# Tile 1's 1/rms from rows, weights cast once, and a one-tile lag in the second phase of a gated-recurrence layer

### What is the reference?

```python
h = rmsnorm(x, norm_g)
xa, ga, xb, gb, ma, mb = jnp.split(h @ w_in, split_points, axis=-1)   # 1024,1024,512,512,1024,1024
xa = causal_depthwise_conv(xa, conv_w, conv_b)                        # 4 taps
ya = rg_lru(xa, ...) * jax.nn.silu(ga)          # a, u from two block matmuls; h_t = a_t h_{t-1} + u_t
yb = multiscale_pool(xb, pool_w, pool_scale) * jax.nn.silu(gb)
merged = jax.nn.sigmoid(ma) * (ya @ w_proj_lru) + jax.nn.sigmoid(mb) * (yb @ w_proj_pool)
x = x + merged @ w_out                                                # second phase from here
gate = jax.nn.sigmoid(rmsnorm(x, ple_norm_g) @ w_ple_gate)
x = x + gate * (p @ w_ple_proj)
return rmsnorm(x, final_g)      # rmsnorm(x, g) = x * rsqrt(mean(x*x) + 1e-6) * g
```

### What does the change do?

In the second phase the norm's vector is multiplied into the gate weights while they are cast on ScalarE, and 1/rms becomes the scale of the tanh, so that the transposes take a plain bf16 copy of x and VectorE's norm product goes. The gate follows its tile after one step instead of two, the transposes stand between the two halves of the gate, and the final scale of t-2 stands ahead of the gate's products of t-1 on VectorE. GpSimd's order is kept; its first 1/rms is computed with a factor of 4 inside, which halves the result for the tanh. In the first phase tile 1's sums of squares come from four row loads squared with an accumulator, spread by scaled identities and a matmul; its norms go to steps 5 to 7; the square roots stand at the head of ScalarE's odd steps; the scan's product and the norms stand between the taps. Projection weights are cast once and stored from SBUF, w_out is cast in eight pieces.

```diff
...
@@ -38,7 +39,7 @@
-        return [(1, k) for k in {6: (0, 1, 2, 3), 7: (4, 5, 6, 7)}.get(s, ())]
+        return [(1, k) for k in {5: (0, 1), 6: (2, 3, 4), 7: (5, 6, 7)}.get(s, ())]
...
@@ -336,18 +350,27 @@
+                def load_pg(k):
+
+                    if k >= 2:
+                        e.wait_ge(a_wpg, k - 1)
+                    e.dma_start(out=stage[k % 2][:], in_=w_pg_d[:, k]).then_inc(d_st[k % 2], 16)
...
+                    if q == 0:
+                        load_rows1(0, 1, xin[:], d_xin)
+                        load_rows1(1, 1, xalt, d_xalt)
+                    if q == 1:
+                        load_rows1(2, 2, x23, d_x23)
+                    if q in (1, 2, 3, 4):
+                        load_x1(2 * q - 2)
+                        load_x1(2 * q - 1)
...
@@ -357,28 +380,31 @@
-                    if 16 <= n + 2 < NQ:
+                    if 0 <= n < 8:
+                        store_wp(n)
+                    if 8 <= n + 2 < NQ:
                         load_wp(n + 2)
...
@@ -388,6 +414,8 @@
+                e.wait_ge(a_wpg, 8)
+                e.dma_start(out=fg[:], in_=fg_d.partition_broadcast(128)).then_inc(d_st[1], 16)
...
@@ -426,16 +454,20 @@
-                def cast_proj(i):
-                    e.dma_start(out=scr_wp[2 * i:2 * i + 2, :, 0:8, :], in_=w_pl_d[2 * i:2 * i + 2]).then_inc(d_scrp, 16)
-                    e.dma_start(out=scr_wp[2 * i:2 * i + 2, :, 8:12, :], in_=w_pp_d[2 * i:2 * i + 2]).then_inc(d_scrp, 16)
-
-                def rstd(src, dst, a_sem, a_n, p_sem, i, n):
+                def cast_weights(i):
+
+                    if i < 8:
+                        e.dma_start(out=scr_wout[:, i], in_=w_out_d[:, i]).then_inc(d_scrw, 16)
+                    else:
+                        e.dma_start(out=scr_wpe, in_=w_pe_d).then_inc(d_scrw, 16)
+
+                def rstd(src, dst, a_sem, a_n, p_sem, i, n, w=1.0):
                     e.wait_ge(a_sem, a_n)
-                    e.tensor_scalar(out=dst, in0=src, scalar1=1.0 / D, scalar2=EPS, op0=ALU.mult,
+                    e.tensor_scalar(out=dst, in0=src, scalar1=w / D, scalar2=w * EPS, op0=ALU.mult,
                                     op1=ALU.add).then_inc(p_sem, 1)
                     e.wait_ge(p_sem, 2 * i + 1)
                     e.tensor_tensor(out=dst, in0=dst, in1=col(MH).broadcast_to([128, n]), op=ALU.pow).then_inc(p_sem, 1)
...
@@ -477,20 +509,12 @@
-                    if 19 <= q < 23:
-                        cast_proj(q - 19)
-                    if q == 26:
-                        e.dma_start(out=scr_wout, in_=w_out_d).then_inc(d_scrw, 16)
-                    if q == 28:
-                        e.dma_start(out=scr_wpe, in_=w_pe_d).then_inc(d_scrw, 16)
-                    if q == 30:
-                        e.dma_start(out=scr_wpg, in_=w_pg_d).then_inc(d_scrw, 16)
...
+                    if q == 4:
+                        rstd(stat1[:, 0, 1, :], stat1[:, 1, 1, :], a_s1, 4, p_s1, 0, 4)
...
@@ -500,6 +524,10 @@
+                    if 9 <= q < 17:
+                        load_wp(q - 9)
+                    if q >= 20 and q % 2 == 0 and (q - 20) // 2 < 9:
+                        cast_weights((q - 20) // 2)
...
@@ -535,16 +563,6 @@
-                    if 1 <= q <= 4:
-                        for k in range(2 * q - 2, 2 * q):
-                            if k == 1:
-                                e.wait_ge(a_s1, 2)
-                                e.tensor_tensor(out=sq1[:, 3, :], in0=sq1[:, 0, :], in1=sq1[:, 1, :], op=ALU.add).then_inc(p_s1, 1)
...
@@ -565,7 +583,7 @@
                 for t in range(NU + 2):
                     if t < NU:
-                        rstd(stat2[:, 0, t:t + 1], stat2[:, 1, t:t + 1], a_s2, t + 1, p_r2, t, 1)
+                        rstd(stat2[:, 0, t:t + 1], stat2[:, 1, t:t + 1], a_s2, t + 1, p_r2, t, 1, 4.0)
                     if t >= 2:
                         rstd(stat2[:, 2, t - 2:t - 1], stat2[:, 3, t - 2:t - 1], a_s3, t - 1, p_r3, t - 2, 1)
...
@@ -603,8 +621,8 @@
-                        e.wait_ge(p_s1, 7)
-                        e.matmul(bank[:], lhsT=ones[:], rhs=sq1[:, 3, :], start=True, stop=True).then_inc(full, 1)
+                        e.wait_ge(v_s0, 11)
+                        e.matmul(bank[:], lhsT=ones[:], rhs=thb[:], start=True, stop=True).then_inc(full, 1)
...
@@ -652,11 +670,11 @@
-                for t in range(NU + 2):
+                for t in range(NU + 1):
...
@@ -665,18 +683,17 @@
-                    if t >= 2:
-                        i = t - 2
-                        b = i % 3
-                        if i == 0:
-                            e.wait_ge(d_wpg, 16)
-                            e.wait_ge(d_wpe, 16)
-                        for h in range(2):
+                    for h in range(2):
+                        if t >= 1:
+                            i = t - 1
+                            b = i % 3
                             bank, full = claim2(e, "g%d" % h, i)
                             if h == 0:
                                 e.wait_ge(a_t2, i + 1)
+                                if i == 0:
+                                    e.wait_ge(a_wpg, 8)
                             for k in range(8):
-                                ins = e.matmul(bank[:], lhsT=x1nT[b][:, k, :], rhs=w_pg[:, k, h * 512:(h + 1) * 512],
+                                ins = e.matmul(bank[:], lhsT=x1T[b][:, k, :], rhs=w_pg[:, k, h * 512:(h + 1) * 512],
                                                start=(k == 0), stop=(k == 7))
                             ins.then_inc(full, 1)
...
@@ -686,14 +703,13 @@
-                    if 1 <= t <= NU:
-                        i = t - 1
-                        e.wait_ge(v_n2, i + 1)
-                        if i >= 2:
-                            e.wait_ge(a_t2, i - 1)
-                        for k in range(8):
-                            ins = e.transpose(tp[i % 2][:, k, :], x1n[i % 3][:, k * 128:(k + 1) * 128], ident[:])
-                        ins.then_inc(pe_t2, 1)
+                        if h == 0 and t < NU:
+                            e.wait_ge(a_x1, 2 * t + 2)
+                            if t >= 2:
+                                e.wait_ge(a_t2, t - 1)
+                            for k in range(8):
+                                ins = e.transpose(tp[t % 2][:, k, :], x1b[t % 3][:, k * 128:(k + 1) * 128], ident[:])
+                            ins.then_inc(pe_t2, 1)
...
@@ -701,36 +717,50 @@
+                def square_rows1(b):
+                    if b == 0:
+                        e.wait_ge(d_xin, 16)
+                        src = xin[:]
+                    elif b == 1:
+                        e.wait_ge(d_xalt, 16)
+                        src = xalt
+                    else:
+                        e.wait_ge(d_x23, 16)
+                        src = x23[:, b - 2, :]
+                    e.activation(out=src, in_=src, func=AF.Square, accum_out=stat1[:, 0, 1, b:b + 1]).then_inc(a_s1, 1)
...
+                def transposed(i):
+
+                    e.wait_ge(pe_t2, i + 1)
+                    if i >= 3:
+                        u = use2["g1", i - 3]
+                        e.wait_ge(full2[u % NB2], u // NB2 + 1)
+                    e.activation(out=x1T[i % 3][:], in_=tp[i % 2][:], func=AF.Copy).then_inc(a_t2, 1)
...
-                e.wait_ge(d_cst, 16)
-                e.activation(out=cst[:, TMP:TMP + 8], in_=cst[:, LAM:LAM + 8], func=AF.Exp, scale=-1.0).then_inc(a_sp, 1)
-                e.wait_ge(a_sp, 1)
-                e.activation(out=cst[:, TMP:TMP + 8], in_=cst[:, TMP:TMP + 8], func=AF.Ln, bias=1.0).then_inc(a_sp, 1)
+                e.wait_ge(v_zero, 1)
+                e.activation(out=stat2[:, 3, 0:1], in_=cst[:, EP:EP + 1], func=AF.Exp).then_inc(a_sp, 1)
                 for k in range(8):
                     e.wait_ge(d_xc[k], 16)
                     if k >= 3:
                         e.wait_ge(v_s0, max(k - 3, 1))
                     e.activation(out=be[k % 3][:], in_=x0[:, k, :], func=AF.Square).then_inc(a_s0, 1)
...
@@ -746,6 +776,11 @@
+                    if q % 2 == 1 and 3 <= q <= NQ + 1:
+                        for i in (q - 3, q - 2):
+                            e.wait_ge(p_cl, i + 1)
+                            e.activation(out=be[i % 3][:], in_=be[i % 3][:], func=AF.Sqrt, scale=-1.0,
+                                         bias=1.0).then_inc(a_sq, 1)
...
@@ -757,12 +792,9 @@
-                        spread_rms(1)
-                    if q % 2 == 1 and 3 <= q <= NQ + 1:
-                        for i in (q - 3, q - 2):
-                            e.wait_ge(p_cl, i + 1)
-                            e.activation(out=be[i % 3][:], in_=be[i % 3][:], func=AF.Sqrt, scale=-1.0,
-                                         bias=1.0).then_inc(a_sq, 1)
+                        bank = filled1(e, "rb", 1)
+                        e.wait_ge(v_h, 8)
+                        e.activation(out=rbc[:], in_=bank[:], func=AF.Copy).then_inc(a_rb, 1)
...
@@ -811,42 +845,47 @@
```

(168 more changed lines are left out.)

70 lines of the change are left out of this document (24 added, 46 removed).

### Where does the old version spend its time?

How to read it: one execution, slowest core, us unless ns; L and a number is a source line. 1 busy time by engine, 2 the same in 40 slices (tenths; PEclk the granted TensorE clock), 3 DMA queues, 4 the chain that set the end, 5 groups by cost and what they waited for, 6 DMA issues and landing times.

```text
span 1142.2 us, 19177 instructions; the slowest of 8 cores (1114.5 to 1142.2 us)
## 1 busy us (share of the span) xinstructions
PE 1053.8 (92%) x4900; PEld 474.7 (42%) x4900; DVE 885.0 (77%) x1171; ACT 704.0 (62%) x1129; POOL 401.0 (35%) x671
## 2 busy tenths in 40 slices
PE   3767899998899899999999999999999999999993
PEld 0223344443344334444444444444444444444441
DVE  4789989778779688997898898878425777777774
ACT  3877876656677476767776676766213555555553
POOL 3655644434433233342342242232002333333331
PEclk9978889998999989999999999999999999999997
DMA  8944874298377921432331221111662555555541
GB/s 147 194 106 96 111 171 110 47 136 148 85 95 170 167 60 47 127 115 66 111 113 55 65 84 38 57 38 56 201 232 88 164 163 177 164 161 166 174 135 75
DMA packets 68987, 134.61 MB, mean 118 GB/s; under 512 B 7552, under 2 KB 31232, under 8 KB 68480
## 3 DMA queue, kind: packets, MB, share of 16 engines
q1 hardware_dynamic: 49232, 104.35, 28.9%
q0 software_dynamic: 17776, 27.40, 17.7%
q10 hardware_dynamic: 1872, 1.62, 0.8%
HBM read 135.57 MB, written 33.04 MB: 148 GB/s over the span
## 4 chain that ended last, share of the span: by engine, by line
PE 56%; DVE 14%; issue 10%; DMA 9%; ACT 7%; POOL 3%; DVEq 1%; ACTq 0%; POOLq 0%; SPq 0%
PE ps L580 49%; DMA xin<-x 4%; DVE th L1035 3%; DVE xr L1026 3%; ACT junk L849 3%; DVE xr L1038 2%; PE qs L665 2%; DMA xT<-xT 2%; POOL stat L438 2%; DVE bx L878 2%; POOL stat L441 1%; PE qs L679 1%; DMA wp<-scr_wp 1%; DMA w_m_sb<-xT 1%; PE ps L615 1%
## 5 line engine op out<-in xcount | busy, mean ns | idle before, releaser
L580 PE MATMUL ps<-hT,w_f_sb 128*128 128x512 bf16 x1528 | 379.6, 395 | 14.0 <-ACT ba L772 9.5
L580 PEld LDWEIGHTS ps<-hT,w_f_sb 128*128 128x128 bf16 x1528 | 154.2, 101 | 209.8 <-issue 47.0
L580 PE MATMUL ps<-hT,w_m_sb 128*128 128x512 bf16 x1024 | 233.2, 381 | 0.0
L878 DVE SCALAR_TENSOR_TENSOR bx<-xs,cst,bx 128x512 f32<-128x512 f32 x192 | 186.8, 973 | 52.4 <-ACT bx L757 41.0
L580 PEld LDWEIGHTS ps<-hT,w_m_sb 128*128 128x128 bf16 x1024 | 100.7, 98 | 122.7 <-issue 6.4
L526 POOL TENSOR_SCALAR be<-be 128x512 f32<-128x512 f32 x64 | 63.2, 988 | 193.4 <-ACT be L790 192.2
L580 PE MATMUL ps<-x,wp 128*128 128x512 bf16 x512 | 121.8, 381 | 2.3 <-DMA wp<-scr_wp 2.3
L679 PE MATMUL qs<-w_pg_sb,x1nT 128*128 128x512 bf16 x512 | 120.9, 379 | 2.6 <-ACT x1nT L837 2.6
L665 PE MATMUL qs<-w_out_sb,mI 128*128 128x512 bf16 x512 | 115.5, 379 | 0.1
L754 ACT ACTIVATE xs<-ps 128x512 f32<-128x512 f32 x64 | 38.0, 594 | 105.9 <-PE ps L580 99.6
L438 POOL TENSOR_SCALAR stat<-stat 128x1 f32<-128x1 f32 (+1 forms) x70 | 37.5, 536 | 170.9 <-ACT x1n L842 137.6
(11 more groups left out here) (111 smaller groups left out, 1703.5 us busy)
## 6 DMA issues: line engine op xcount, KB each, us to landing
wp<-scr_wp SPq DMA_DIRECT2D x48, 384.0 KB, 3.8
xr<-x SPq DMA_DIRECT2D x32, 512.0 KB, 4.0
y<-xr SPq DMA_DIRECT2D x32, 512.0 KB, 2.6
xT<-xT SPq DMA_DIRECT2D x48, 256.0 KB, 5.1
xin<-x SPq DMA_DIRECT2D x22, 512.0 KB, 5.8
m_scr<-mT SPq DMA_DIRECT2D x64, 128.0 KB, 2.0
mI<-m_scr SPq DMA_DIRECT2D x16, 512.0 KB, 5.1
w_f_sb<-w_in POOLq DMA_DIRECT2D x24, 256.0 KB, 14.7
```

Source lines behind the costliest of these rows:

```text
L580: ins = e.matmul(bank[:], lhsT=w[:, k, :], rhs=src[:, k, :], start=(k == 0), stop=(k == nk - 1))
L878: e.scalar_tensor_tensor(out=y[:], in0=xs[q % 2][:, i:i + T], scalar=col(CW + i * 8 + q % 8), in1=y[:], op0=ALU.mult, op1=ALU.add).then_in ...
```

### What were the times without the change?

| what | value |
|---|---|
| time, median of 3 runs | 1145.96 us (1137.38 to 1146.27) |
| the profiled execution's own time | 1143.69 us |
| its span, slowest core (3); fastest core (0) | 1142.2 us; 1114.5 us |
| busy: TensorE, VectorE, ScalarE, GpSimd | 1053.8, 885.0, 704.0, 401.0 us |

### What was predicted before the run?

The prediction took a second-phase loop of waits through ScalarE, GpSimd and VectorE, 10.75 us a tile against TensorE's 8.3, as the bound: 1146 - 16 (gains) + 74 (loop) = 1204 us, range 1180 to 1226.

### Faster or slower?

The edit cost 2.7% of the run time.

| | before | after |
|---|---|---|
| time, median | 1144.45 us (1137.38 to 1146.27, 4 runs) | 1172.77 us (1172.49 to 1175.99, 4 runs) |
| ratio | | 1.0273, 95% interval 1.0237 to 1.0309: slower |
| spans of the eight cores | 1114.5 to 1142.2 us | 1164.1 to 1171.3 us |
| second phase, first to last matmul, every core | 267.5 to 267.9 us | 313.6 to 313.8 us |
| first matmul of the second phase | 831.0 to 858.4 us | 832.4 to 839.6 us |

A forecast was written before the change was run, and what follows sets the result against it.

The forecast's parts named there:

- The loop: Second phase: chain of waits through ScalarE, GpSimd and VectorE, 10.75 us a tile against 8.28; 74 us more over 30 tiles.
- The gains elsewhere: Outside the loop: tile-1 sum 5.6 us, tail 2.6, earlier start and fewer casting transfers 8; about 16 us.
- An earlier start: Kernel's start: with fewer casting transfers, an estimated gain of 8 us together.
- TensorE's wait of 5.6 us: First phase: the tile-1 sum that came from GpSimd goes, a gain of 5.6 us.
- Fewer casting transfers: Weight casting: with an earlier start, an estimated gain of 8 us together.
- Norms and the scan's product spread between the taps: Steady middle of phase 1: TensorE is full there, so the spread taps bring nothing.
- the tail: End of the kernel: a gain of 2.6 us.
- The way to the other side: Second phase: GpSimd's second 1/rms and casts overlap, TensorE's 8.3 us stays the bound; near 1130 us; faster by over 1%: 0.08.

### Why the forecast had the way right and the size wrong

**Main cause.** The change made the second phase 46 us longer (267.6 to 313.6 us from its first to its last matmul) by closing a loop of waits over GpSimd, VectorE and ScalarE that is longer than TensorE's work on a tile. GpSimd does the first 1/rms of tile t before the final one of t-2; VectorE does the final scale of t-2 before the gate passes of t-1; ScalarE does the final square of t-1 before the casts and the square of t+1. So each tile's square waits for the one before it, once around: 9.87 us a tile, where TensorE needs 8.22. With the two 1/rms swapped on GpSimd, and nothing else, the second phase took 264.9 us and the kernel 1116.3 to 1118.0 us, 1.75% under the kernel before; with the final scale moved behind the gate passes instead, the phase took 267.4 us. The one-tile lag and the new bf16 copies are in both and make it no longer than the 267.6 us before.

**The loop, right in its members, too long in its size.** The forecast named these members and summed 10.75 us. This size is the step that failed: 74 us were forecast for the loop, and the second phase grew by 46 us. Member by member, from the timeline of one tile of the changed kernel (core 1):

| member | forecast, us | measured, us |
|---|---|---|
| square to the end of the first 1/rms (1047.10 to 1049.29) | 2.77 | 2.19 |
| second 1/rms (to 1050.27) | 1.40 | 0.98 |
| final scale (to 1051.58) | 1.29 | 1.31 |
| gate passes (to 1054.87) | 2.93 | 3.29 |
| final square (to 1055.92) | 1.16 | 1.05 |
| two casts (to 1056.96) | 1.20 | 1.04 |
| sum | 10.75 | 9.86 |

1.0 us of the error is in the two 1/rms. Each is a multiply-add and a power on GpSimd, and their cost was taken from a stretch of the kernel before in which the multiply-add ran beside VectorE: 0.75 us there, 0.19 in the changed kernel, where VectorE stands still meanwhile. The gate passes went the other way by 0.36 us. An excess of 1.6 us a tile instead of 2.5 is 48 us over 30 tiles instead of 74.

**The gains elsewhere, forecast at 16 us.** On the slowest core the second phase began 18.8 us earlier and the end took 1.9 us more, a gain of 16.9 us. That the sum was near is luck, as its parts were not.
- An earlier start was to be part of 8 us. The first head starts at 25.9 to 27.4 us after and at 25.4 to 28.0 before, and TensorE's first long wait is 17.0 us after and 16.9 before: nothing.
- TensorE's wait of 5.6 us for tile 1's sums of squares from GpSimd was to go. It is gone, but the row loads that replaced the sum put another load behind them: ScalarE stood 10.45 us for the first rows of tile 2, and step 5 (ScalarE's first copy of its head) started at 75 us instead of 66.5. With that one load issued two steps earlier step 5 started at 62.9 to 65.1 us, the second phase began at 817.6 to 825.4 us instead of 832.4 to 839.6, and the kernel took 1160.75 us. Of these 14 us on the slowest core up to 6 can be the difference between executions: with the second phase alone edited, it began at 827.2 to 833.7.
- Fewer casting transfers were to be the rest of the 8 us. They gave more than everything else: with the old casting put back, the slowest core began its second phase at 860.5 us instead of 839.6, and the kernel took 1193.8 us. In the kernel before, ScalarE waited 37.1 us for rows between 200 and 420 us (core 3); in the changed one 5.6 us:

```profile
ACT xin L708 <- DMA xin<-x: 37.1, 5, 13.0
```

```profile
ACT xin L724 <- DMA xin<-x: 5.6, 3, 3.2
```

- Norms and the scan's product spread between the taps were to bring nothing. They cost a little: with the old order of VectorE put back step 8 started at 102.2 to 104.0 us instead of 109.2 to 110.1, as, by the timeline, tile 1's norms were done before the taps and not between and behind them. That lead was lost again by step 12. The second phase then began 4 to 10 us earlier on the slowest core (829.3 us against 833.7 and 839.6 in two executions with the new order), and what made that is open.
- 2.6 us were forecast at the tail, from TensorE's last waits for the transposed tile. These waits are gone, and with the two 1/rms swapped the second phase is 2.7 us shorter than in the kernel before (264.9 against 267.6), about the forecast gain, but nothing of it shows in the changed kernel, where the loop sets the pace. From the last matmul to the end it is 18.1 us after and 16.2 before.

**The way to the other side** that was named, that GpSimd's second 1/rms and the casts overlap so far that TensorE's 8.3 us a tile stays the bound, did not come about in the changed kernel. TensorE became the bound when one of the two orders was turned round, and then not by overlap but because the loop was open.

### What carries over to other kernels?

With in-order engines, follow one tile's result from engine to engine until the walk is back where it began one tile later, and add up that loop; it bounds the stage although no engine in it is full. An engine that is 30% busy, as GpSimd was here, can set the pace by the order of two short calls; here it helped to put first what feeds the older tile. And when transfers are added, look which load stands behind them, and which engine's list waits for that load.

### What did the hardware show that was not expected?

GpSimd's 128x1 multiply-add, the first half of a 1/rms, has no fixed cost. In the kernel before, core 3, two of them beside VectorE:

```profile
1091.50 0.69 DVE L1038 SCALAR_TENSOR_TENSOR xr<-th,xr 128x512 f32<-128x512 f32 x1
1091.73 0.51 POOL L438 TENSOR_SCALAR stat<-stat 128x1 f32<-128x1 f32 x1 [4.27 <-ACT x1n L842]
...
1093.06 1.28 DVE L1044 SCALAR_TENSOR_TENSOR x1n<-xr,stat,g2b 128x1024 bf16<-128x1024 f32 x1 [0.87 <-POOL stat L441]
...
1093.65 0.75 POOL L438 TENSOR_SCALAR stat<-stat 128x1 f32<-128x1 f32 x1 [0.70 <-ACT junk L849]
```

Both end some 0.05 us behind the VectorE pass that was under way (1092.24 after 1092.19, 1094.40 after 1094.34): they waited for it. It is so throughout 860 to 1060 us: of 47 such instructions 40 began while one of these two kinds of VectorE pass was under way, and 39 of them ended 0.04 to 0.06 us behind it, after 0.24 to 1.06 us. One that began 0.03 us into a pass took 0.19 us, and three that began with a pass, or 0.04 us ahead of it, took 0.18 us. With VectorE idle (changed kernel, 860 to 1060 us) the mean is 186 ns against 555 before, and with the two 1/rms swapped, where 24 of them begin during VectorE's passes from PSUM and take 0.18 us each, it is 187 ns:

```profile
1039.93 0.69 DVE L1067 SCALAR_TENSOR_TENSOR xr<-qs,xr 128x512 f32<-128x512 f32 x1 [0.83 <-PE qs L684]
1039.97 0.18 POOL L470 TENSOR_SCALAR stat<-stat 128x1 f32<-128x1 f32 x1 [4.20 <-ACT junk L889]
```

The passes that held GpSimd up read two tensors from SBUF, this one reads one from PSUM and one from SBUF. The Trainium skill, page "SBUF — State Buffer", section "Who interferes with whom", says that a VectorE instruction with two SBUF inputs contends with a GpSimd instruction that reads SBUF, and one with at most one, outside the two-port performance modes, does not. The traces agree: 0.51 and 0.75 us beside the former, 0.18 beside the latter.
